# Column sums of squares moved between wider matmuls, in a two-layer transformer kernel

## The chip, the cores and the metric

The kernel runs on one core of a Trainium2 chip. TensorE (PE) does matrix products and writes them to eight banks of PSUM; VectorE (DVE), ScalarE (ACT) and GpSimd (POOL) do the elementwise work; SyncE (SP) issues most DMAs. Each engine has one instruction queue and works through it in order; semaphores tie the queues together. The metric is device microseconds of one execution, as the median of several runs; less is better.

## The reference

Two transformer blocks follow each other on 512 tokens of width 1024, all in fp32. What the change touches is four kinds of normalisation inside the two attention parts, each a sum of squares over features, a root, and a factor for each token:

```
# first block
c_q, c_kv, ... = split(u @ w_in)                     # ranks 256 and 128
q  = rms_norm(c_q, q_norm)  @ w_uq                   # latent attention (mla), 4 heads
kv = rms_norm(c_kv, kv_norm) @ w_ukv
hm = mlstm_chunkwise(silu(conv(m_q)), silu(conv(m_k)), m_v, gates)      # 4 heads of 128
hm = rms_norm(hm, mlstm_norm)                        # per head
mix = concat(mla_out, sigmoid(m_o) * hm) @ w_out
# second block
od = (softmax(q1 k1) - lam * softmax(q2 k2)) @ dv    # differential attention (df), 4 heads of 128
od = rmsnorm(od, subln_g) * (1 - lambda_init)        # per head
of = softmax(qf kf + forget biases) @ fv             # forgetting attention (fx), 8 heads of 64
```

Gated feed-forward layers and further norms stand around these parts and are not touched.

## The kernel before, in words

Everything stays on chip with features on the 128 partitions and the 512 tokens along the free side. Weights arrive as slabs of 128x1024, one DMA each, in one fixed stream. ACT makes a rounded copy of a slab (`w_hi`, by `slab_hi`), DVE the remainder (`w_lo`, by `slab_lo`), and PE multiplies with three matmuls (`three`, L811 to L815: high by high, low by high, high by low). One output tile of 128x512 over width 1024 takes 24 such matmuls, 512 columns wide ("wide" below). The order on each engine is that in which the code is written out. A planner (`plan_psum`) walks the uses of every PSUM bank in order; `claim` makes PE wait, at the first matmul into a bank, until the bank's last user is done.

A sum of squares over features is a matmul too: a 128x128 piece of squares is the weight, a column of ones the moving side, one column comes out ("narrow"). The product is plain fp32, so each of these matmuls leaves two records in the trace. The factor for each token is spread over the partitions by four more fp32 matmuls, 128 columns wide each (`spread`, `head_spread`).

The places of the change, in the order of the program:

- *Rank stage.* After the first values and gates, PE makes the ranks cq0, cq1 and ckv, then the twelve tiles of `DENSE` in the order mq0, mk0, mo0, mq1, ... (L1008). After mq0 stand the sums for cq (8 matmuls) and ckv (4), after mk0 the two spreads. ACT takes the two roots (`root`) before the first convolution, DVE the reciprocals (`inverse_root`) and, after the second convolution, the scaling of the ranks (`ranks_scaled`).
- *mLSTM stage.* The first attention runs four mLSTM heads and then four latent heads, in steps: at each step PE transposes the probabilities of three steps ago, scores the new block, at every second step multiplies with the values, and then does the step's fill from the table `FILLS`. Fills use bank 7 (`STAT_BANK`) in turn. Step 23 fills the expansion qn3, step 24 the sums of all four mLSTM heads (`mlstat`, 16 matmuls), steps 26 to 29 the spreads.
- *Forget-value stage.* The differential attention ends; DVE scales the last context out of bank 5 in two passes (`df_head`, L2576 and L2577). PE multiplies the values `fv` of the forgetting attention in four slabs, two k-blocks each; in each block four token tiles fv0 to fv3 get three matmuls, in banks 3, 4, 5, 6. After the first slab stand the sums of the four differential heads, after the second their spreads. ACT squares the heads into two buffers in turn (L1807), each time waiting until PE has read the buffer, so the squares and the sums alternate.

Of the kernel before, what the change touches and what calls it, by code (L numbers as in the profile page):

```python
# [24 lines left out]
P = 128  # L25
# [143 lines left out]
def eighth(m, step):  # L169
# [4 lines left out]
              16: "qpe2", 17: "qpe3", 19: "kn2", 20: "kn3", 21: "qn2", 23: "qn3"}  # L174
EXPANDED = list(EXPANSIONS.values())
EXPANSION_SLAB = {key: ("exp0", "exp1", "exp2")[(key in ("kn0", "kn1", "kn2", "kn3", "qn0", "qn1")) + 2 * (key in ("qpe2", "qpe3", "qn2", "qn3"))]
                  for key in EXPANDED}
# [5 lines left out]
                   | {ML_STAT: ("mlstat", 0, KD)} | {ML_SPREAD + h: (f"mlnorm{h}", 0, KD) for h in range(ML_H)}  # L183
# [112 lines left out]
def plan_psum(sem):  # L296
# [19 lines left out]
    def fill(key):  # L316
# [10 lines left out]
        elif key == "mlstat":  # L327
            use(("stat", "ml"), STAT_BANK, (sem.stat_ready, NORM_NO["ml"] + 1), (sem.ml_mean, 1))
        elif key[:6] == "mlnorm":
            h = int(key[6])  # L330
            filled = (sem.spread_ready, NORM_NO["ml"] + 1) if h == ML_H - 1 else (sem.ml_spread, h + 1)
            use(("spread", f"ml{h}"), STAT_BANK, filled, (sem.head_normed, h + 1))
        else:
            use(key, STAT_BANK, slab(key), (sem.projected, PROJECTED.index(key) + 1))

    def attention(g):
# [3 lines left out]
        for v in range(units_of(g)):  # L340
# [65 lines left out]
    for t in range(ST):  # L406
        use(f"fv{t}", t + 3, slab("fv", 3), split(f"fv{t}"))
# [34 lines left out]
class Semaphores:  # L442


    def __init__(self, new):
# [73 lines left out]
        self.ml_stat = new("ml_stat")  # L519
# [27 lines left out]
        self.df_stat = new("df_stat")  # L547
# [5 lines left out]
def build(nc, xT, pT_in, pos_in, cols_in, square_in, onehot_in, relb_in, stream, out):  # L553
    scratch = nc.dram_tensor("bias_rows", [DF_H, S], F32, kind="Internal").ap()
    with ExitStack() as ctx:
# [247 lines left out]
        def _(pe):  # L803
# [35 lines left out]
            def features(key, slot, blk, xs):  # L839

                o = claim(key)
                for k, x in enumerate(xs):
                    last = three(o[:, :], slab(0, slot, blk + k), x, k == 0, k == len(xs) - 1)
                return last
# [46 lines left out]
            def stat(name):  # L891

                o = claim(("stat", name))
                if name == "cq":
                    pe.wait_ge(sem.sq_done, SQ0[name] + 2)
                    for i in range(ST):
                        for k in range(2):
                            last = pe.matmul(o[:, i:i + 1], early[:, RANK_SQ[k], i * P:(i + 1) * P], col("one"), start=k == 0, stop=k == 1)
                    last.then_inc(sem.stat_ready, 1)
                    return  # L900
                squares = [early[:, RANK_SQ[2]] if name == "ckv" else t(PROB if name in ("ffn_pre", "pre_2", "mlp_pre_2") else SSUM)]
# [9 lines left out]
                last.then_inc(sem.stat_ready, 1)  # L911

# [95 lines left out]
            for n, name in enumerate(DENSE):  # L1008
                features(name, arrived(name), 0, every).then_inc(sem.slab_used, 1)
                if n == 0:  # L1010
                    stat("cq")
                    stat("ckv")
                elif n == 1:
                    spread("cq")
                    spread("ckv")
                elif n == 8:
# [26 lines left out]
            def head_stats(name, squares, done):  # L1043

                o = claim(("stat", name))
                for h in range(4):
                    pe.wait_ge(sem.sq_done, SQ0[name] + h + 1)
                    for i in range(ST):
                        last = pe.matmul(o[:, h * ST + i:h * ST + i + 1], squares(h)[:, i * P:(i + 1) * P], col("one"), start=True, stop=True)
                    last.then_inc(sem.stat_ready if h == 3 else done, 1)  # L1050
# [28 lines left out]
            def first_fill(key, first, end):  # L1079
# [3 lines left out]
                elif key == "mlstat":  # L1083
                    head_stats("ml", lambda h: early[:, ML_SQ[h]], sem.ml_stat)
# [166 lines left out]
            def df_stats():  # L1251
                head_stats("df", lambda h: t(SQ + h % 2), sem.df_stat)

            def df_spreads():

                pe.wait_ge(sem.rstd_done, NORM_NO["df"] + 1)
                for h in range(DF_H):
                    head_spread("df", h, sem.df_spread)

            for n in range(KD // 2):  # L1260
                slot = arrived("fv", n)
                for k in (2 * n, 2 * n + 1):
                    for i in range(ST):
                        o = claim(f"fv{i}") if k == 0 else bank[uses[f"fv{i}"][0]]
                        x = [part_[:, k, i * P:(i + 1) * P] for part_ in (u_hi, u_lo)]
                        last = three(o[:, :], x, slab(0, slot, (k % 2) * ST, S), k == 0, k == KD - 1)
                last.then_inc(sem.slab_used, 1)
                if n == 0:
                    df_stats()
                elif n == 1:  # L1270
                    df_spreads()
# [114 lines left out]
        def _(act):  # L1386
# [170 lines left out]
            root("cq", Q_RANK)  # L1557
            root("ckv", KV_RANK)

# [14 lines left out]
            for i, name in enumerate(DENSE):  # L1574
# [14 lines left out]
                if n >= 2:  # L1589
# [3 lines left out]
                                     bias=col("conv_b", c)).then_inc(sem.conv_start, 1)  # L1593
                if n:
# [9 lines left out]
            def first_filled(key):  # L1604
# [6 lines left out]
                elif key == "mlstat":  # L1611
# [183 lines left out]
            attention("df", {"df": softmax_exp("df")}, lambda step: None, df_filled)  # L1795

            slab_hi(SLAB0["fv"])
            act.wait_ge(sem.forget_abs, 1)
# [4 lines left out]
            for h in range(DF_H):  # L1803
                act.wait_ge(sem.ctx_scaled, h + 1)
                if h >= 2:
                    act.wait_ge(sem.df_stat, h - 1)
                nc.scalar.activation(t(SQ + h % 2), kept[:, h], ACT.Square).then_inc(sem.sq_done, 1)  # L1807
# [118 lines left out]
        def _(dve):  # L1926
# [340 lines left out]
            inverse_root("cq")  # L2267
            inverse_root("ckv")
# [24 lines left out]
            for i, name in enumerate(DENSE):  # L2293
                if name[1] == "o":
# [3 lines left out]
                    if i < len(DENSE) - 1:  # L2298
                        slab_lo(SLAB0[name] + 1)
                    continue  # L2300
# [8 lines left out]
                dve.wait_ge(sem.conv_start, n + 1)  # L2309
                for d in range(1, TAPS):  # L2310
# [8 lines left out]
                if n == 1:  # L2319
                    ranks_scaled()  # L2320
                elif n == 2:
# [14 lines left out]
            def first_taken(key):  # L2336
                if key[:3] == "qpe":
                    qpe_taken(key)
                elif key == "mlstat":
# [566 lines left out]
```

## Time and profile before

| | us |
|---|---|
| runs | 1374.32, 1368.92, 1373.74; median 1373.74 |
| the profiled execution | 1373.86 |
| its span, from first to last instruction | 1372.1 |
| PE busy, of the span | 1306.8 (95%) |
| mean granted clock of TensorE | 0.987 |

The records of matmuls overlap, since they are pipelined, so a matmul's cost is read from the distance of the starts of two that follow each other, not from its length. The granted clock is a share of full speed: 1.00 is 2.4 GHz, 0.50 is 1.2 GHz. The weight loads stand beside the matmuls as a row of their own (PEld).

### The profile page before, as it was taken

Reading aid. Unit: us, or ns where it says so; the run is one execution under the profiler, and the core shown is the slowest. Engines: PE = TensorE matmul, PEld = TensorE weight load, DVE = VectorE, ACT = ScalarE, POOL = GpSimd, SP = SyncE. Lnnn points to the kernel's source line nnn. Section 1 sums busy time; section 2 is a strip of 40 time slices with the busy share of each in tenths; the row PEclk is TensorE's granted clock in tenths of the full one; section 3 lists DMA queues with packets and bytes.
Section 4 is the critical chain, followed back from the end, with each engine's and each line's share of the span. In section 5 each row is a group of like instructions: output and inputs, shape, how many; then the busy total and the mean of one; then the engine's idle time right before and its main releaser. Section 6 shows DMA issues by size and latency. Waiting matters only on the chain.

```text
span 1372.1 us, 17737 instructions
## 1 busy us (share of the span) xinstructions
PE 1306.8 (95%) x6524; PEld 1101.4 (80%) x6524; DVE 768.7 (56%) x1235; ACT 549.5 (40%) x909; POOL 45.4 (3%) x47
## 2 busy tenths in 40 slices
PE   7999898899999999999999998999899999999996
PEld 6887787798888888888778887788798788888886
DVE  5866566465544444322684886677586622355334
ACT  5646545543322323322553654456442322223221
POOL 4000000000000000000030000000000000000002
PEclk9999999999999999999999999999999999999998
DMA  5222100412233223333223322321312232232322
GB/s 186 68 92 87 32 30 2 138 40 69 92 99 99 92 92 123 108 107 98 86 93 107 108 79 87 102 72 32 107 47 77 81 104 96 91 104 92 108 92 77
DMA packets 36957, 119.94 MB, mean 87 GB/s; under 512 B 4492, under 2 KB 6540, under 8 KB 36896
## 3 DMA queue, kind: packets, MB, share of 16 engines
q1 hardware_dynamic: 36320, 117.46, 26.7%
q0 software_dynamic: 576, 1.65, 0.4%
q8 instruction: 40, 0.66, 0.2%
q14 instruction: 21, 0.17, 0.0%
HBM read 111.74 MB, written 2.11 MB: 83 GB/s over the span
## 4 chain that ended last, share of the span: by engine, by line
PE 73%; DVE 16%; ACT 5%; issue 3%; DMA 2%; POOL 1%; POOLq 0%; SPq 0%; ACTq 0%; DVEq 0%
PE bank L813 23%; PE bank L815 23%; PE bank L814 23%; DVE w_lo L1936 3%; DVE tiles L1936 2%; DVE arena L1936 2%; DMA raw_slab<-in_stream 1%; DVE tiles L1939 1%; ACT w_hi L1395 1%; DVE negmax L2154 1%; DVE probsT L1936 1%; DVE arena L1939 1%; PE bank L961 1%; PE bank L910 1%; ACT arena L1416 1%
## 5 line engine op out<-in xcount | busy, mean ns | idle before, releaser
L1936 DVE TENSOR_TENSOR w_lo<-raw_slab,w_hi 128x1024 fp32r<-128x1024 f32 x198 | 243.1, 1228 | 289.4 <-ACT w_hi L1395 271.6
L813 PE MATMUL bank<-u_hi,w_hi 128*128 128x512 f32 x824 | 324.8, 394 | 6.3 <-DVE w_lo L1936 2.6
L815 PE MATMUL bank<-u_hi,w_lo 128*128 128x512 f32 x824 | 321.9, 391 | 0.0
L814 PE MATMUL bank<-u_lo,w_hi 128*128 128x512 f32 x824 | 321.8, 391 | 0.0
L813 PE MATMUL bank<-arena,w_hi 128*128 128x512 f32 (+1 forms) x692 | 263.2, 380 | 16.0 <-DVE w_lo L1936 7.9
L1395 ACT ACTIVATE w_hi<-raw_slab 128x1024 fp32r<-128x1024 f32 x188 | 198.0, 1053 | 180.9 <-PE bank L815 176.8
L815 PE MATMUL bank<-arena,w_lo 128*128 128x512 f32 (+1 forms) x692 | 260.0, 376 | 0.0
L814 PE MATMUL bank<-arena,w_hi 128*128 128x512 f32 (+1 forms) x692 | 259.9, 376 | 0.0
L813 PEld LDWEIGHTS bank<-u_hi,w_hi 128*128 128x128 f32 x824 | 155.4, 189 | 40.9 <-DVE w_lo L1936 3.5
L815 PEld LDWEIGHTS bank<-u_hi,w_lo 128*128 128x128 f32 x824 | 155.2, 188 | 33.1
L814 PEld LDWEIGHTS bank<-u_lo,w_hi 128*128 128x128 f32 x824 | 155.5, 189 | 30.9
L813 PEld LDWEIGHTS bank<-arena,w_hi 128*128 128x128 f32 x692 | 130.7, 189 | 44.5 <-DVE w_lo L1936 7.1
L815 PEld LDWEIGHTS bank<-arena,w_lo 128*128 128x128 f32 x692 | 130.6, 189 | 23.9
L814 PEld LDWEIGHTS bank<-arena,w_hi 128*128 128x128 f32 x692 | 130.9, 189 | 22.4
L1936 DVE TENSOR_TENSOR tiles<-tiles 128x512 f32<-128x512 f32 (+3 forms) x119 | 82.0, 689 | 34.4 <-ACT tiles L1672 19.9
L1936 DVE TENSOR_TENSOR tiles<-bank,tiles 128x512 f32<-128x512 f32 (+2 forms) x75 | 51.2, 687 | 72.7 <-PE bank L815 70.1
L1936 DVE TENSOR_TENSOR arena<-tiles,arena 128x512 f32 (+4 forms) x85 | 57.1, 674 | 30.3 <-ACT arena L1721 20.5
L1889 ACT ACTIVATE arena<-tiles 128x512 f32 (+1 forms) x32 | 20.2, 632 | 105.8 <-DVE tiles L1936 105.8
L1515 ACT ACTIVATE tiles<-bank,negmax 128x128 f32<-128x128 f32 (+3 forms) x80 | 41.8, 525 | 47.3 <-DVE negmax L2154 43.5
L1496 ACT ACTIVATE probsT<-bank 128x128 fp32r<-128x128 f32 (+1 forms) x80 | 34.8, 435 | 57.8 <-PE bank L961 57.7
L813 PE MATMUL bank<-w_hi,u_hi 128*128 128x512 f32 x96 | 39.9, 416 | 9.9 <-DVE u_lo L1939 8.0
L1721 ACT ACTIVATE arena<-tiles 128x512 f32 (+1 forms) x22 | 13.9, 632 | 83.6 <-DVE tiles L1936 83.6
(258 smaller groups left out, 1552.3 us busy)
## 6 DMA issues: line engine op xcount, KB each, us to landing
raw_slab<-in_stream SPq DMA_DIRECT2D x206, 512.0 KB, 3.4
arena<-arena SPq DMA_DIRECT2D x32, 128.0 KB, 2.3
residual<-in_xT SPq DMA_DIRECT2D x8, 256.0 KB, 8.2
out_hT<-residual SPq DMA_DIRECT2D x16, 128.0 KB, 1.7
arena<-forget_rows SPq DMA_DIRECT2D x8, 128.0 KB, 2.3
tiles<-in_pT POOLq DMA_DIRECT2D x2, 256.0 KB, 3.0
tiles<-bias_rows POOLq DMA_DIRECT2D x1, 512.0 KB, 3.9
early<-in_positions POOLq DMA_DIRECT2D x1, 256.0 KB, 3.6
```

The source lines that it names most:

```text
L813: pe.matmul(o, ws[0], xs[0], start=first, stop=False)
L814: pe.matmul(o, ws[0], xs[1], start=False, stop=False)
L815: return pe.matmul(o, ws[1], xs[0], start=False, stop=last)
L910: last = pe.matmul(o[:, i:i + 1], square_[:, i * P:(i + 1) * P], col("one"), start=n == 0, stop=n == len(squares) - 1)
L961: last = pe.transpose(o[:, j * P:(j + 1) * P], tiles[:, src, j * P:(j + 1) * P], ident)
L1395: nc.scalar.activation(w_hi[:, s % 2], raw[:, s % 2], ACT.Copy).then_inc(sem.slab_hi, 1)
L1496: nc.scalar.activation(transposed(0, v % ST), by_key_tile(o, w), ACT.Copy).then_inc(sem.pT_hi, 1)
L1515: nc.scalar.activation(tiles[:, PROB + exp_slot(a, n, j), 0:w], o[:, 0:w], ACT.Exp, bias=negmax[:, e:e + 1], accum_out=rowsum[:, e:e + 1]) ...
L1721: nc.scalar.activation(arena[:, at(m, it, 2)], t(SQ + m), ACT.Copy).then_inc(sem.hidden_hi, 1)
L1889: nc.scalar.activation(arena[:, at(i, it, 2)], t(SQ + i), ACT.Copy).then_inc(sem.hidden_hi, 1)
L1936: return nc.vector.tensor_tensor(o, a, b, op)
L1939: return nc.vector.scalar_tensor_tensor(o, a, s, b, op0, op1, accum_out=accum_out)
```

## The change

It moves where sums, roots and spreads stand, and changes some buffers:

- Rank stage: the sums stand inside mk0, after each of its eight blocks of three matmuls (two narrow ones for cq after each of the first four, one for ckv after each of the others); the spreads stand inside mo0, after its fourth and sixth block. ACT takes the roots after the start of the second convolution, DVE the reciprocals there, and the scaling of the ranks after mo0.
- mLSTM stage: qn3 fills step 22, the sums of heads 0 and 1 step 23, those of heads 2 and 3 step 24.
- Forget-value stage: ACT squares each differential head into a tile of its own, heads 0 to 2 inside the attention, one step after DVE scaled them, head 3 right after. The sums stand after the first block (two heads), the second and the third; the spreads after the fifth and the sixth, two heads each. fv2 and fv3 change banks (6 and 5). Bank 5 counts as free after DVE's first pass over the context.

The core of the diff:

```diff
-              16: "qpe2", 17: "qpe3", 19: "kn2", 20: "kn3", 21: "qn2", 23: "qn3"}
+              16: "qpe2", 17: "qpe3", 19: "kn2", 20: "kn3", 21: "qn2", 22: "qn3"}
...
-                   | {ML_STAT: ("mlstat", 0, KD)} | {ML_SPREAD + h: (f"mlnorm{h}", 0, KD) for h in range(ML_H)}
+                   | {ML_STAT - 1 + n: (f"mlstat{n}", 0, KD) for n in range(2)} | {ML_SPREAD + h: (f"mlnorm{h}", 0, KD) for h in range(ML_H)}
...
-                free = {"ml": (sem.sq_done, SQ0["ml"] + u // ST + 1), "df": (sem.ctx_scaled, u // ST + 1)}
+                free = {"ml": (sem.sq_done, SQ0["ml"] + u // ST + 1), "df": (sem.ctx_read, u // ST + 1)}
...
-        use(f"fv{t}", t + 3, slab("fv", 3), split(f"fv{t}"))
+        use(f"fv{t}", (3, 4, 6, 5)[t], slab("fv", 3), split(f"fv{t}"))
...
+            def rank_stat(n):
+                name, i = ("cq", n) if n < ST else ("ckv", n - ST)
+                if i == 0:
+                    claim(("stat", name))
+                    pe.wait_ge(sem.sq_done, SQ0[name] + SQUARES[name])
...
+            def rank_spread(k):
+                if k in (3, 5):
+                    spread("cq" if k == 3 else "ckv")
...
-                features(name, arrived(name), 0, every).then_inc(sem.slab_used, 1)
-                if n == 0:
-                    stat("cq")
-                    stat("ckv")
-                elif n == 1:
-                    spread("cq")
-                    spread("ckv")
+                features(name, arrived(name), 0, every, {1: rank_stat, 2: rank_spread}.get(n)).then_inc(sem.slab_used, 1)
...
+                    if k == 0:
+                        df_stat(0)
+                        df_stat(1)
+                    elif k in (1, 2):
+                        df_stat(k + 1)
+                    elif k in (4, 5):
+                        df_spreads(*range(2 * k - 8, 2 * k - 6))
                 last.then_inc(sem.slab_used, 1)
-                if n == 0:
-                    df_stats()
-                elif n == 1:
-                    df_spreads()
...
-            root("cq", Q_RANK)
-            root("ckv", KV_RANK)
...
+                if n == 1:
+                    root("cq", Q_RANK)
+                    root("ckv", KV_RANK)
...
+            def df_square(h):
+                act.wait_ge(sem.ctx_scaled, h + 1)
+                nc.scalar.activation(early[:, MIX_LO + h], kept[:, h], ACT.Square).then_inc(sem.sq_done, 1)
...
+                if n == 1:
+                    inverse_root("cq")
+                    inverse_root("ckv")
...
-                    link(nc.vector.tensor_scalar(kept[:, h], o[:, :], DOWN, CLAMP, ALU.mult, ALU.min))
+                    nc.vector.tensor_scalar(kept[:, h], o[:, :], DOWN, CLAMP, ALU.mult, ALU.min).then_inc(sem.ctx_read, 1)
+                    dve.wait_ge(sem.ctx_read, h + 1)
```

On PE, around mq0's end and mk0's start (mq0 in bank 1, mk0 in bank 2), the queue was:

```order
L815 MATMUL bank1<-u_hi,w_lo 128x512
L898 MATMUL bank7<-cols,early_50 128x1 x8
L910 MATMUL bank4<-cols,early_50 128x1 x4
L813 MATMUL bank2<-u_hi,w_hi 128x512
L814 MATMUL bank2<-u_lo,w_hi 128x512
L815 MATMUL bank2<-u_hi,w_lo 128x512
```

and in the changed kernel:

```order
L816 MATMUL bank1<-u_hi,w_lo 128x512
L814 MATMUL bank2<-u_hi,w_hi 128x512
L815 MATMUL bank2<-u_lo,w_hi 128x512
L816 MATMUL bank2<-u_hi,w_lo 128x512
L918 MATMUL bank7<-cols,early_50 128x1 x2
L814 MATMUL bank2<-u_hi,w_hi 128x512
L815 MATMUL bank2<-u_lo,w_hi 128x512
L816 MATMUL bank2<-u_hi,w_lo 128x512
L918 MATMUL bank7<-cols,early_50 128x1 x2
```

The twelve sums, one run of rows before, are now pairs (later single ones) between mk0's blocks of three.

On ACT, in the same stage (`rstds` are the roots, the first rows on `early` the convolutions' starts and, behind the table load, the sigmoid-weighted unit), before:

```order
L1395 ACTIVATE w_hi<-raw_slab 128x1024
L1424 ACT_TABLE_LOAD
L1424 ACTIVATE rstds<-bank,cols 128x4 x2
L1395 ACTIVATE w_hi<-raw_slab 128x1024
L1592 ACTIVATE early<-tiles,cols 128x512
L1395 ACTIVATE w_hi<-raw_slab 128x1024
L1592 ACTIVATE early<-tiles,cols 128x512
L1565 ACT_TABLE_LOAD
L1565 ACTIVATE early<-early 128x512
```

and in the changed kernel:

```order
L1411 ACTIVATE w_hi<-raw_slab 128x1024 x2
L1605 ACTIVATE early<-tiles,cols 128x512
L1411 ACTIVATE w_hi<-raw_slab 128x1024
L1605 ACTIVATE early<-tiles,cols 128x512
L1440 ACT_TABLE_LOAD
L1440 ACTIVATE rstds<-bank,cols 128x4 x2
L1578 ACT_TABLE_LOAD
L1578 ACTIVATE early<-early 128x512
```

The two roots stand behind both convolution starts now, with their table load, and the next table load right behind them.

On PE in the forget-value stage (fv0 to fv3 in banks 3 to 6; `tiles` and `early` hold the squares), before:

```order
L815 MATMUL bank4<-w_hi,u_lo 128x512
L813 MATMUL bank5<-w_hi,u_hi 128x512
L814 MATMUL bank5<-w_lo,u_hi 128x512
L815 MATMUL bank5<-w_hi,u_lo 128x512
L813 MATMUL bank6<-w_hi,u_hi 128x512
L814 MATMUL bank6<-w_lo,u_hi 128x512
L815 MATMUL bank6<-w_hi,u_lo 128x512
...
L815 MATMUL bank6<-w_hi,u_lo 128x512
L1049 MATMUL bank7<-cols,tiles 128x1 x16
L813 MATMUL bank3<-w_hi,u_hi 128x512
```

and in the changed kernel:

```order
L816 MATMUL bank4<-w_hi,u_lo 128x512
L814 MATMUL bank6<-w_hi,u_hi 128x512
L815 MATMUL bank6<-w_lo,u_hi 128x512
L816 MATMUL bank6<-w_hi,u_lo 128x512
L814 MATMUL bank5<-w_hi,u_hi 128x512
L815 MATMUL bank5<-w_lo,u_hi 128x512
L816 MATMUL bank5<-w_hi,u_lo 128x512
L1054 MATMUL bank7<-cols,early_50 128x1 x8
L814 MATMUL bank3<-w_hi,u_hi 128x512
...
L816 MATMUL bank5<-w_hi,u_lo 128x512
L1054 MATMUL bank7<-cols,early_50 128x1 x4
```

Bank 6 stands ahead of bank 5 in each block, and the run of sixteen sums is cut into eight, four and four, a block apart.

## Rows read from the trace of the kernel before

**Rows 1.** Page, part 1: busy us, share of the span, instructions

```profile
PE 1306.8 (95%) x6524; PEld 1101.4 (80%) x6524; DVE 768.7 (56%) x1235; ACT 549.5 (40%) x909; POOL 45.4 (3%) x47
```

**Rows 2.** Timeline, PE, rank stage: start, us, engine, line, tiles, count [idle <-releaser]

```profile
62.35 1.84 PE L898 MATMUL bank<-cols,early 128*128 128x1 f32 x16
64.05 1.03 PE L910 MATMUL bank<-cols,early 128*128 128x1 f32 x8
66.64 0.80 PE L813 MATMUL bank<-u_hi,w_hi 128*128 128x512 f32 x1 [1.55 <-DVE w_lo L1936]
74.79 1.95 PE L919 MATMUL bank<-square,rstds 128*128 128x128 f32 x16
76.49 0.48 PE L813 MATMUL bank<-u_hi,w_hi 128*128 128x512 f32 x1
```

**Rows 3.** Timeline, ACT and DVE, rank stage

```profile
66.22 0.42 ACT L1424 ACTIVATE rstds<-bank,cols 128x4 f32<-128x4 f32 x2
66.52 0.33 DVE L2017 RECIPROCAL rstds<-rstds 128x4 f32<-128x4 f32 x2
...
76.01 0.80 ACT L1592 ACTIVATE early<-tiles,cols 128x512 f32<-128x512 f32 x1
76.83 1.28 ACT L1565 ACT_TABLE_LOAD   x1
```

**Rows 4.** Windows: length, busy of PE PEld DVE ACT POOL, PEclk, DMA share, GB/s

```profile
66.60:72.20 5.60, 5.56 (x13) 4.46 (x14) 4.22 (x7) 1.69 (x3) 0.00 (x0) 0.51 0.57 187
853.80:857.30 3.50, 3.50 (x11) 2.78 (x11) 2.40 (x5) 2.69 (x4) 0.00 (x0) 0.52 0.30 87
```

**Rows 5.** Timeline, PE: a burst of eight records between wide matmuls

```profile
316.70 0.95 PE L910 MATMUL bank<-cols,tiles 128*128 128x1 f32 x8
317.51 0.49 PE L813 MATMUL bank<-u_hi,w_hi 128*128 128x512 f32 x1
```

**Rows 6.** Timeline, PE, mLSTM stage

```profile
198.50 0.41 PE L961 MATMUL bank<-square,tiles 128*128 128x128 f32 x2
...
201.37 3.73 PE L1049 MATMUL bank<-cols,early 128*128 128x1 f32 x32 [0.37 <-DVE arena L1939]
204.96 0.63 PE L961 MATMUL bank<-square,tiles 128*128 128x128 f32 x3
...
210.45 1.16 PE L1057 MATMUL bank<-square,rstds 128*128 128x128 f32 x8 [0.61 <-DVE rstds L2021]
```

**Rows 7.** Timeline, DVE, mLSTM stage

```profile
195.41 0.68 DVE L1939 SCALAR_TENSOR_TENSOR arena<-bank,arena 128x512 fp32r<-128x512 f32 x1
...
198.27 0.68 DVE L2154 TENSOR_REDUCE negmax<-bank 128x1 f32<-128x512 f32 x1
...
200.62 0.69 DVE L1939 SCALAR_TENSOR_TENSOR arena<-bank,arena 128x512 fp32r<-128x512 f32 x1 [0.74 <-ACT arena L1410]
```

**Rows 8.** Timeline, PE, forget-value stage

```profile
844.43 0.50 PE L813 MATMUL bank<-w_hi,u_hi 128*128 128x512 f32 x1 [1.91 <-DVE early L2577]
...
850.18 3.77 PE L1049 MATMUL bank<-cols,tiles 128*128 128x1 f32 x32 [1.37 <-ACT tiles L1807]
853.81 0.78 PE L813 MATMUL bank<-w_hi,u_hi 128*128 128x512 f32 x1
...
857.30 0.40 PE L815 MATMUL bank<-w_hi,u_lo 128*128 128x512 f32 x1
...
860.97 3.73 PE L1057 MATMUL bank<-square,rstds 128*128 128x128 f32 x32
864.46 0.48 PE L813 MATMUL bank<-w_hi,u_hi 128*128 128x512 f32 x1
```

**Rows 9.** Timeline, DVE, last differential head

```profile
843.22 0.69 DVE L2576 TENSOR_SCALAR early<-bank 128x512 f32<-128x512 f32 x1
843.94 0.43 DVE L2577 TENSOR_SCALAR early<-early 128x512 f32<-128x512 f32 x1
```

**Rows 10.** Waits, ACT: engine, tile, line <- released by: us, times, longest

```profile
ACT tiles L1515 <- DVE negmax L2154: 43.5, 33, 2.8
```

More of the change, by code:

```diff
@@ L843, in features @@
                     last = three(o[:, :], slab(0, slot, blk + k), x, k == 0, k == len(xs) - 1)
+                    if between:
+                        between(k)
                 return last
@@ L893, in stat @@
                 o = claim(("stat", name))
[L894 to L901, printed above, removed]
+                squares = [t(PROB if name in ("ffn_pre", "pre_2", "mlp_pre_2") else SSUM)]
                 if ADDS[name]:
@@ L911, in stat @@
                 last.then_inc(sem.stat_ready, 1)
+            def rank_stat(n):
[3 more added lines that the diff above has]
+                    pe.wait_ge(sem.sq_done, SQ0[name] + SQUARES[name])
+                tiles_ = RANK_SQ[0:2] if name == "cq" else RANK_SQ[2:3]
+                o = bank[uses[("stat", name)][0]]
+                for k, tile in enumerate(tiles_):
+                    last = pe.matmul(o[:, i:i + 1], early[:, tile, i * P:(i + 1) * P], col("one"), start=k == 0, stop=k == len(tiles_) - 1)
+                if i == ST - 1:
+                    last.then_inc(sem.stat_ready, 1)
+            def rank_spread(k):
+                if k in (3, 5):
+                    spread("cq" if k == 3 else "ckv")
             def spread(name):
@@ L1041, in ml_score, with head_stat @@
                       True, True).then_inc(sem.score_ready, 1)
[L1043 to L1050, printed above, removed]
+            def head_stat(name, h, square_, o):
+                pe.wait_ge(sem.sq_done, SQ0[name] + h + 1)
+                for i in range(ST):
+                    last = pe.matmul(o[:, h * ST + i:h * ST + i + 1], square_[:, i * P:(i + 1) * P], col("one"), start=True, stop=True)
+                if h == 3:
+                    last.then_inc(sem.stat_ready, 1)
             def head_spread(name, h, done):
@@ L1249, in _, with df_stat, df_spreads @@
             attention("df", {"df": df_score}, {"df": lambda h, j: pair(VH + j, VL + j, cols_=slice(h * P, (h + 1) * P))})
-            def df_stats():
-                head_stats("df", lambda h: t(SQ + h % 2), sem.df_stat)
-            def df_spreads():
+            def df_stat(h):
+                if h == 0:
+                    claim(("stat", "df"))
+                head_stat("df", h, early[:, MIX_LO + h], bank[uses[("stat", "df")][0]])
+            def df_spreads(*heads):
                 pe.wait_ge(sem.rstd_done, NORM_NO["df"] + 1)
-                for h in range(DF_H):
+                for h in heads:
                     head_spread("df", h, sem.df_spread)
@@ L2299, in _ @@
                         slab_lo(SLAB0[name] + 1)
+                    if name == "mo0":
+                        ranks_scaled()
                     continue
```

42 lines of the change are left out of this document (22 added, 20 removed).

## The prediction, made before the changed kernel ran

> **What bounds the kernel now.** I read the page's busy shares first. TensorE (PE) is busy 95% of a 1372.1 us span, DVE 56%, ACT 40% [rows 1]: what the change is worth is what it does to PE's idle time and clock, and a delay of PE in one stage is carried to the end. Then I read the granted clock by windows and PE's timeline in the three stages that the change touches, and last ACT and DVE there. In each stage PE shows the same: narrow matmuls with idle time beside them, and behind them, in two of the stages, wide matmuls at 0.43 us instead of 0.23. The 0.23 is 16 wide ones from 857.30 to 860.97 [rows 8]; the 0.43 is 13 in 5.60 us, at a granted clock of 0.51, the 1.2 GHz level [rows 4]. A narrow matmul leaves two records in the trace, which I call passes. They take 0.11 us each: 16 from 62.35 to 64.05 [rows 2], 32 from 860.97 to 864.46 [rows 8].
>
> **Rank stage (mq0, mk0, mo0).** Before, 24 passes follow mq0 (62.35 to about 65.1), then PE idles 1.55 us until DVE has converted mk0's slab, at 66.64 [rows 2]. The edit leaves DVE's order ahead of that conversion as it was, so mk0 starts at 66.64 again. The passes stood in a wait that stays: taking them out from there is worth nothing, and between mk0's matmuls they are on the path.
>
> What does a pass cost there? Bursts of 8, 16 and 32 passes cost 0.10 to 0.11 each (8 from 316.70 to 317.51, with the next wide one 0.1 late [rows 5]): nothing fixed that a shorter burst would save. I take 0.11 at the 2.4 GHz level, and 0.21, an estimate by the ratio of 0.43 to 0.23, at the 1.2 GHz level.
>
> And the clock? Before the fall, PE had run narrow passes and then idled; now it idles 4.1 us straight, so I take the fall as it was: 5.6 us at 0.51. In these a block of three wide and four passes takes 3 x 0.43 + 4 x 0.21 = 2.1 us, so 2.6 blocks, 8 wide and 10 passes, fit. The other 16 wide and 14 passes take 3.7 + 1.5. Together 10.8 us, against 8.15 before (66.64 to 74.79 [rows 2]): **+2.65**. The ends: 0 if the clock doesn't fall (24 x 0.23 + 24 x 0.11 = 8.2), +7.2 if it stays low throughout (24 x 0.43 + 24 x 0.21 = 15.4), and -2.6 if it doesn't fall and passes cost nothing.
>
> The Trainium skill (TensorE: Matmul & The Clock Gate, section "Step-by-step: what each phase is for") says that PE draws a weight load ahead, beside the matmul in flight. By that, a pass that stands alone between wide ones could be nearly free, and mk0 would cost what it did. The trace agrees for wide ones, whose loads don't show in the 0.23; no row here has fewer than eight passes between matmuls 512 wide. It is the second rival below.
>
> Then the roots. ACT now takes them after the second convolution's start, so after mk0. In the old trace ACT ends that start 2.0 us after mk0's last wide matmul (76.01 + 0.80, against 74.79); the table load that stood behind it ends at 78.11 [rows 3]. It now loads the root's table, and the sigmoid-weighted unit's table follows. The reciprocal starts 0.30 after the roots (66.22, 66.52 [rows 3]), and the first of two takes some 0.2: PE may spread at about 3.9 us after mk0. It comes there after a last pass pair and 12 wide, 0.2 + 2.8 = 3.0. So **+0.9** of idle that wasn't there; the 16 spread passes cost 1.7 as before [rows 2]. The ends are 0 and +1.5 (if the ACT chain is held a little longer). The later ACT table and DVE's scaling of the ranks are hidden by the rest of mo0, over 4 us of PE work; without that cover the 1.28 us table load would be added.
>
> Stage: **+3.55**.
>
> **mLSTM stage.** The expansion qn3 moves one step ahead, the sums of heads 0 and 1 into the step that it left, heads 2 and 3 stay. All use bank 7. Before, the statistics wait 0.37 us for the split of qn3 (200.62 + 0.69), run 3.6 us to 204.96, and the spread stands at 210.45, behind ACT's gates, tables and root and DVE's reciprocal [rows 6, 7].
>
> After: qn3 can start when qn2's split leaves bank 7, at 195.41 + 0.68 = 196.1 [rows 7]; six wide take 1.4, to 197.5. The step's transpose and 512-column scores (about 5.5 wide) take 1.3, to 198.8. Now the first half wants bank 7, but DVE takes that step's row maximum (0.68) before it splits qn3 (0.69): about 200.4, 1.5 us of idle in which PE's queue is stopped with the next step behind it. Sixteen passes to 202.2, the next step's work (198.50 to 201.37 less its idle, 2.4 [rows 6]) to 204.6, the second half to 206.4. That is 1.4 later than 204.96, and the chain to the spread follows from it; the transposes it begins with get the full clock, which gives 0.1 back: **+1.3**. The 3.6 us of passes are the same number in both. Ends: -0.6 (the 0.61 idle at 210.45 goes and nothing is added) and +2.5 (1.5 idle and 1.8 of passes bring the clock down for the 2.4 us behind them).
>
> **Forget-value stage (fv).** Three edits help here. (a) fv2 now has bank 6, free long before, and fv3 the context's bank 5, which is released after DVE's first pass over it, not its second. Before, both stood behind a wait of 1.91 us that ended at 844.43 [rows 8], 0.06 after the second pass (843.94 + 0.43 [rows 9]). Now fv2's 0.69 us run in the wait, and fv3 starts at 843.22 + 0.69 + 0.06 = 843.97, instead of 845.12: **-1.15**. (b) The squares are made earlier, in memory of their own, so the 1.37 us wait for ACT at 850.18 goes: **-1.37**. Three of the four stand in the differential attention; ACT's exponentials there and in the other heads wait 43.5 us for DVE's maxima [rows 10], which hides 3 x 0.6; without that cover PE would wait up to 1.8. (c) The passes come in bursts of 16, 8 and 8 with 12 wide between, so I take the clock as kept. Before, it was 0.52 from 853.8 to 857.3 [rows 4]: 8 wide took 3.49 [rows 8] instead of 1.84, 1.65 lost, less 0.1 for the first wide one after any burst: **-1.55**. The 64 passes cost what they did. Nothing is late next in this stage: the spreads come 24 wide matmuls, 5.5 us, after the last sum, and roots and reciprocal took 0.42 + 0.33 in the rank stage [rows 3]. Stage: **-4.05**; ends -4.5 (the first wide wait nearly gone) and 0 (attention after it is held elsewhere), with -2.5 if the clock falls all the same.
>
> **Sum.** 3.55 + 1.3 - 4.05 = +0.8. The profiled execution took 1373.86 us (1.76 around the span), 0.12 above the median of the runs, 1373.74: **1374.7 us**.
>
> **Rivals.**
> 1. *Slower: the clock stays at the 1.2 GHz level through mk0*, because passes stand between its wide matmuls, and falls behind the burst pieces of the other stages too. For it: all falls in these stages follow narrow passes with idle time. Against it: the spread burst of 3.49 us brought no fall (the wide one behind it, at 864.46, lasts 0.48, that at 853.81 0.78 [rows 8]). Price: 7.2 + 0.9 + 2.5 - 2.5 = +8.1, 1382.0 us. It decides the sign for good when mk0 takes over about 14 us.
> 2. *Passes between wide matmuls are hidden.* mk0 costs 8.15 as before; 0.9 + 1.3 - 4.05 = -1.85, 1372.0 us. Against it speaks the even 0.11.
> 3. *The fv gain is given back*: the next attention's first scores wait for copied rows or a slab instead of PE. 3.55 + 1.3 = +4.85, 1378.7 us. For it: SP issues the copies of the forget rows in this stage, behind a slab's load. Against it: the chain of ACT and DVE that makes them stands ahead of the sums and isn't lengthened.
>
> **How the numbers follow.** Forecast 0.50 (its own range 1371 to 1378), rival 1 0.15, rival 2 0.15, rival 3 0.12; 0.08 for a gain that no row shows (1366 or so). A measurement of this kernel can tell 0.5% from no change, that is 6.9 us: its runs lie between 1368.92 and 1374.32. Only two thirds of rival 1 lies beyond +6.9, 0.10; beyond -6.9 most of the last case, 0.07; the rest 0.83. The range 1367 to 1381 takes in the forecast, rivals 2 and 3 and part of rival 1, and leaves out about 0.17.
>
> **What would show it.** mk0's first wide matmul at 66.6 after 4 us of idle, mk0 about 10.8 us long, a wait of 0.9 for the reciprocal in mo0; the first mLSTM sums waiting 1.5 us for bank 7, and the spread 1.3 later relative to the step before; in fv one wait of about 0.9 instead of 1.91 and 1.37, and no 0.43 intervals. It is wrong if mk0 starts earlier than now, if passes alone cost under 0.05 or the clock stays down past mk0, or if the stage from fv's first matmul to the next attention's first scores isn't about 4 us shorter.

## The result, and the profile after

The changed kernel takes 1381.22 us (median of 20 runs, 1375.82 to 1386.30), the kernel before in the same sessions 1372.93 (20 runs, 1368.92 to 1378.08). The ratio is 1.0056, with a 95% interval from 1.0044 to 1.0069: 7.7 us slower, 6.0 to 9.5. The middle of that is beyond the 0.5% (6.9 us) that the prediction called measurable, the lower end is not; the median lies just past the upper end of the prediction's range (1381).

The profiled execution took 1386.01 us, one of the slower ones (span 1384.2, mean granted clock 0.978 against 0.987 before). Its rows show where time goes, and lie some 5 us above the median. PE's row of the page, which answers to [rows 1]:

```profile
PE 1317.5 (95%) x6524; PEld 1111.0 (80%) x6524; DVE 768.7 (56%) x1235; ACT 549.8 (40%) x909; POOL 45.5 (3%) x47
```

PE has the same 6524 records and 10.7 us more busy time: in this execution the added time is mostly not waiting, it is matmuls at the lower clock.

*Rank stage* ([rows 2, 3]). PE's timeline: start, us, engine, line, operands, count, and in brackets the idle time before the row and what ended it. Then ACT and DVE.

```profile
66.04 0.80 PE L814 MATMUL bank<-u_hi,w_hi 128*128 128x512 f32 x1 [4.07 <-DVE w_lo L1957]
66.64 0.63 PE L815 MATMUL bank<-u_lo,w_hi 128*128 128x512 f32 x1
67.06 0.63 PE L816 MATMUL bank<-u_hi,w_lo 128*128 128x512 f32 x1
67.49 0.85 PE L918 MATMUL bank<-cols,early 128*128 128x1 f32 x4
68.20 0.77 PE L814 MATMUL bank<-u_hi,w_hi 128*128 128x512 f32 x1
...
79.72 0.77 PE L814 MATMUL bank<-u_hi,w_hi 128*128 128x512 f32 x1
80.29 0.63 PE L815 MATMUL bank<-u_lo,w_hi 128*128 128x512 f32 x1
80.72 0.56 PE L816 MATMUL bank<-u_hi,w_lo 128*128 128x512 f32 x1
81.12 0.28 PE L918 MATMUL bank<-cols,early 128*128 128x1 f32 x2
81.26 0.48 PE L814 MATMUL bank<-u_hi,w_hi 128*128 128x512 f32 x1
...
85.15 1.13 PE L932 MATMUL bank<-square,rstds 128*128 128x128 f32 x8 [0.90 <-DVE rstds L2038]
```

```profile
84.46 0.42 ACT L1440 ACTIVATE rstds<-bank,cols 128x4 f32<-128x4 f32 x2
...
84.82 0.26 DVE L2038 RECIPROCAL rstds<-rstds 128x4 f32<-128x4 f32 x2 [1.13 <-ACT rstds L1440]
```

mk0 starts after 4.07 us of idle, where the 24 passes and 1.55 us of idle stood, and its wide matmuls stand 0.42 to 0.57 apart to the last block. It lasts 15.22 us (66.04 to 81.26), 8.15 before. The wait for the reciprocal is 0.90. The windows, which answer to [rows 4] (length, busy of PE, PEld, DVE, ACT, POOL, granted clock, DMA share, GB/s): all of mk0, the mLSTM stage from the first sums to the spread, the forget-value stage from the first sums to the end of the second.

```profile
66.04:81.26 15.22, 15.22 (x49) 12.93 (x49) 3.84 (x5) 0.82 (x1) 0.00 (x0) 0.51 0.21 69
207.92:222.10 14.18, 13.89 (x78) 13.69 (x78) 3.52 (x11) 6.66 (x13) 0.00 (x0) 0.64 0.11 37
858.14:866.67 8.53, 8.53 (x38) 7.37 (x36) 3.94 (x5) 3.66 (x5) 0.00 (x0) 0.60 0.18 63
```

*mLSTM and forget-value stages* ([rows 6, 8, 9]), PE's timeline, and DVE's two passes over the last context:

```profile
207.92 1.95 PE L1054 MATMUL bank<-cols,early 128*128 128x1 f32 x16 [1.38 <-DVE arena L1960]
209.72 0.41 PE L974 MATMUL bank<-square,tiles 128*128 128x128 f32 x2
...
213.09 3.41 PE L1054 MATMUL bank<-cols,early 128*128 128x1 f32 x16
216.36 0.88 PE L974 MATMUL bank<-square,tiles 128*128 128x128 f32 x3
...
222.10 1.16 PE L1063 MATMUL bank<-square,rstds 128*128 128x128 f32 x8 [0.29 <-DVE rstds L2042]
...
857.32 0.50 PE L814 MATMUL bank<-w_hi,u_hi 128*128 128x512 f32 x1 [0.77 <-DVE early L2598]
...
858.14 2.33 PE L1054 MATMUL bank<-cols,early 128*128 128x1 f32 x16
860.34 0.77 PE L814 MATMUL bank<-w_hi,u_hi 128*128 128x512 f32 x1
```

```profile
856.58 0.69 DVE L2598 TENSOR_SCALAR early<-bank 128x512 f32<-128x512 f32 x1
857.30 0.43 DVE L2600 TENSOR_SCALAR early<-early 128x512 f32<-128x512 f32 x1
```

The first half of the mLSTM sums waits 1.38 us and takes 1.8; the step behind it (209.72 to 213.09) takes 3.4 and the second half 3.27 (213.09 to 216.36), at the low level from 210.8 on. In the forget-value stage one wait of 0.77 stands for the 1.91 and 1.37 of before, and fv3 follows DVE's first pass; but here the clock falls in the first sums (2.2 us for 16), and the wide ones behind are 0.43 apart.

### The profile page after: what moved, and what is told of

The parts are those of the page before. It is cut to its first block, busy times and chain, and to the rows that moved or that the text cites. A ratio compares the mean times of both kernels' runs of the same rounds, so it can differ in the third digit from the quotient of the medians.

```text
span 1384.2 us, 17737 instructions
## 1 busy us (share of the span) xinstructions
PE 1317.5 (95%) x6524; PEld 1111.0 (80%) x6524; DVE 768.7 (56%) x1235; ACT 549.8 (40%) x909; POOL 45.5 (3%) x47
## 4 chain that ended last, share of the span: by engine, by line
PE 75%; DVE 15%; ACT 5%; issue 3%; DMA 1%; POOL 0%; POOLq 0%; SPq 0%; ACTq 0%; DVEq 0%
PE bank L814 24%; PE bank L815 23%; PE bank L816 23%; DVE w_lo L1957 3%; DVE tiles L1957 2%; DVE arena L1957 2%; DVE tiles L1960 1%; ACT w_hi L1411 1%; DMA raw_slab<-in_stream 1%; DVE negmax L2175 1%; DVE probsT L1957 1%; PE bank L974 1%; DVE arena L1960 1%; PE bank L906 1%; PE bank L1054 1%
## 5 line engine op out<-in xcount | busy, mean ns | idle before, releaser
L814 PEld LDWEIGHTS bank<-u_hi,w_hi 128*128 128x128 f32 x824 | 156.4, 190 | 43.5 <-DVE w_lo L1957 6.3
L1531 ACT ACTIVATE tiles<-bank,negmax 128x128 f32<-128x128 f32 (+3 forms) x80 | 41.8, 524 | 45.4 <-DVE negmax L2175 41.6
```

Of the source, the lines that this page charges most:

```text
L814: pe.matmul(o, ws[0], xs[0], start=first, stop=False)
L1531: nc.scalar.activation(tiles[:, PROB + exp_slot(a, n, j), 0:w], o[:, 0:w], ACT.Exp, bias=negmax[:, e:e + 1], accum_out=rowsum[:, e:e + 1]) ...
```

## The experiments

Each ran several times beside the kernel before. Differences are ratios times 1373, with their 95% intervals. Besides the times I compare the length of three stages in the profiles, each between two rows of PE's timeline that all kernels have; in the changed kernel they are these:

```profile
38.61 1.05 PE L932 MATMUL bank<-square,rstds 128*128 128x128 f32 x8
143.84 0.47 PE L814 MATMUL bank<-arena,w_hi 128*128 128x512 f32 x1 [0.64 <-DVE tiles L1957]
199.22 0.48 PE L814 MATMUL bank<-arena,w_hi 128*128 128x512 f32 x1 [1.23 <-DVE u_lo L1957]
240.96 0.41 PE L974 MATMUL bank<-square,tiles 128*128 128x128 f32 x2 [1.39 <-DVE tiles L2193]
840.36 0.50 PE L814 MATMUL bank<-u_hi,w_hi 128*128 128x512 f32 x1 [0.26 <-DVE tiles L1957]
894.86 0.30 PE L974 MATMUL bank<-square,tiles 128*128 128x128 f32 x1 [0.33 <-DVE tiles L2193]
```

Pairwise they give 105.23, 41.74 and 54.50 us. All kernels (bold: the stage's code differs from before in that kernel):

| kernel | ratio to before (interval) | rank | mLSTM | forget-value |
|---|---|---|---|---|
| before | | 96.96 | 37.28 | 55.62 |
| the change | 1.0056 (1.0044 to 1.0069) | **105.23** | **41.74** | **54.50** |
| rank_only | 1.0074 (1.0045 to 1.0103) | **104.01** | 38.85 | 57.22 |
| ml_only | 1.0039 (1.0019 to 1.0058) | 95.93 | **44.72** | 57.23 |
| fv_only | 0.9976 (0.9961 to 0.9991) | 96.79 | 38.86 | **51.35** |
| rank_bunched | 1.0032 (1.0015 to 1.0049) | **100.32** | **43.38** | **51.31** |
| extra_mk0 | 1.0055 (1.0038 to 1.0072) | **103.46** | 37.30 | 55.65 |
| extra_mk1 | 1.0025 (1.0009 to 1.0041) | **99.53** | 37.30 | 55.65 |
| qn3_early | 0.9986 (0.9968 to 1.0005) | 95.95 | **37.16** | 53.98 |
| fv_warm | 0.9958 (0.9944 to 0.9972) | **94.29** | 37.30 | **51.37** |
| after_warm | 1.0009 (0.9994 to 1.0023) | **98.34** | **44.00** | **51.35** |
| ml_warm | 0.9990 (0.9974 to 1.0005) | 96.70 | **37.12** | 58.79 |
| fv_qn3 | 0.9958 (0.9943 to 0.9974) | 96.56 | **37.14** | **51.32** |
| fv_qn3_warm | 0.9970 (0.9954 to 0.9985) | **95.64** | **38.77** | **52.89** |

Stages of unchanged code spread too (rank 95.9 to 97.0, mLSTM 37.3 to 38.9, forget-value 54.0 to 58.8), so one profile of before is not the whole of before.

### The three parts apart, and the rank sums in one piece

rank_only, ml_only and fv_only put one part of the diff each on the kernel before. rank_bunched is the changed kernel with the sums behind mk0's last block:

```diff
-features(name, ..., {1: rank_stat, 2: rank_spread}.get(n))
+features(name, ..., {1: rank_stats, 2: rank_spread}.get(n))
+def rank_stats(k):
+    if k == KD - 1:
+        for n in range(2 * ST):
+            rank_stat(n)
```

Expected of rank_only: 

> Only the rank stage's part of the change, on the kernel before. Theory T (with 24 narrow passes between mk0's wide matmuls the clock stays at the 1.2 GHz level through the whole of mk0): mk0 lasts about 15.2 us as in the changed kernel's profile, against 8.15 before, the wait for the reciprocal in mo0 is 0.9, and the time is the kernel before's +7 to +8.5 us. Rival N (what the changed kernel's profile shows in mk0 is that one execution's state; in most executions the clock comes back after some 5.6 us as the prediction has it): +3.5 us. Rival D (the loss comes mostly from the mLSTM stage's clock and from clock falls later): under +2 us.

Expected of ml_only: 

> Only the mLSTM stage's part of the change: the sums in two halves around a step, the expansion qn3 a step earlier. Theory T: the first half waits some 1.4 us for bank 7 and the step and the second half run at the 1.2 GHz level: +2.5 to +4 us. Rival N (the clock is kept there in most executions): +1.3 us. Rival G (the earlier expansion gives the time back by the spread): within 0.6 us of the kernel before.

Expected of fv_only: 

> Only the forget-value stage's part of the change: banks, early squares, sums between fv's blocks. Theory T: the waits shrink (1.91 and 1.37 us to about 0.8), but the sums between the blocks bring the clock down for part of the stage: -1 to -2.5 us against the kernel before. The prediction's sum: -4.05 us, the clock kept. Rival 3 of the prediction (the gain is given back in the attention behind it): 0.

Expected of rank_bunched: 

> The changed kernel, but the 24 rank passes all behind mk0's last block, none between its blocks. Theory T (passes between the wide matmuls keep the clock down): mk0 starts after the same 4 us of idle, at the 1.2 GHz level, and the clock comes back inside it; 24 wide take 8 to 8.5 us and the passes 2.7 behind them: 10.5 to 11.2 instead of 15.2, so 4 to 4.7 us faster than the changed kernel, about +4 us against the kernel before. Rival U (the 4 us of idle ahead of mk0 keep the clock down, whatever stands between its matmuls): all 24 wide at 0.43, mk0 and the passes 14 to 15 us, no more than 1 us faster than the changed kernel.

Measured: rank_only 1381.64 us (6 runs; +10.2, from +6.2 to +14.1), ml_only 1379.23 (12 runs; +5.4, +2.6 to +8.0), fv_only 1369.04 (11 runs; -3.3, -5.4 to -1.2), rank_bunched 1377.53 (12 runs; +4.4, +2.1 to +6.7).

In rank_only's profile mk0 lasts 13.99 us (66.61 to 80.60); its distances fall from 0.43 to 0.23 only after 78.58. That is a little shorter than Theory T's 15.2; the time's interval takes in T's +7 to +8.5 and leaves out rivals N (+3.5) and D (under +2), which fall. ml_only's median is above the 4 us that Theory T allowed, and its interval leaves out rivals N (+1.3) and G (within 0.6). Its profile says why: the clock is at half speed from 199.6, late in the first half of the sums, to past the second, and the whole step and the second half lie in it (window of 12 us, columns as above):

```profile
200.00:212.00 12.00, 12.00 (x58) 12.00 (x58) 2.49 (x6) 4.54 (x8) 0.00 (x0) 0.50 0.14 44
```

fv_only's interval takes in the prediction's -4.05, and also a part of Theory T's -1 to -2.5; the profile decides between them, with the clock kept:

```profile
845.10:855.00 9.90, 9.86 (x60) 8.69 (x60) 5.89 (x8) 5.61 (x6) 0.00 (x0) 1.00 0.21 64
```

So the fall in the changed kernel's own profile of that stage is not the rule. Five of seven profiles with this code keep the clock there (51.3 to 51.4 us), two don't (52.89 and 54.50). Theory T was too pessimistic on this part, and the prediction's rival 3 (the gain given back, 0 us) falls by the time.

rank_bunched tells theories T and U apart: after the same 4.08 us of idle, with nothing between the wide matmuls, mk0 is done in 7.2 us at a mean clock of 0.76, against 15.2 with passes between. It was not the idle time alone. Its first lines:

```profile
65.52 0.50 PE L814 MATMUL bank<-u_hi,w_hi 128*128 128x512 f32 x1 [4.08 <-DVE w_lo L1962]
...
72.71 2.73 PE L918 MATMUL bank<-cols,early 128*128 128x1 f32 x24
...
76.33 0.39 PE L815 MATMUL bank<-u_lo,w_hi 128*128 128x512 f32 x1
76.56 0.54 PE L816 MATMUL bank<-u_hi,w_lo 128*128 128x512 f32 x1
76.89 0.63 PE L814 MATMUL bank<-u_hi,w_hi 128*128 128x512 f32 x1
```

mk0 and the passes take 9.8 us (65.52 to 75.30), but then the clock falls a second time at 76.6, in mo0, with no idle time ahead of it: as far as the rows show, 24 passes in a row were enough in this execution. The stage is 4.9 us shorter than in the changed kernel, and 3.8 longer than the mean of the profiles with the old code (96.48). By the ratios the time is 3.3 us under the changed kernel's, somewhat less than T's 4 to 4.7 and more than U's 1.

### Useless passes in a kernel that is otherwise the one before

```diff
+                    if extra:
+                        if k < KD - 1:
+                            narrow(extra, k)
+            def narrow(key, k):
+                o = claim(key)
+                for n in range(2 if k < 5 else 1):
+                    pe.matmul(o[:, n:n + 1], early[:, RANK_SQ[0], n * P:(n + 1) * P], col("one"), start=True, stop=True)
-features(name, arrived(name), 0, every)
+features(name, arrived(name), 0, every, DENSE[n + 1] if n == 4 else None)   # extra_mk1; n == 1: extra_mk0
```

Expected of extra_mk1: 

> The kernel before, with 24 narrow passes of no use (4 behind each of the first five blocks, 2 behind two more, into the bank of mo1) between the wide matmuls of mk1, a later dense projection that stands at the 2.4 GHz level without idle time on either side. Theory K (passes between wide matmuls only keep the clock from rising again once it has fallen): the clock stays up, the 24 passes cost 24 x 0.11 = 2.6 us, mk1 lasts 5.5 + 2.6 = 8.1. Theory B (they bring it down by themselves): mk1 or the matmuls behind it run at the 1.2 GHz level for some 4 us or more, 2 us or more on top: +4.6 to +8. Rival H (a pass alone between wide ones is hidden): under +1.5.

Expected of extra_mk0: 

> The kernel before, with the same 24 useless passes between the wide matmuls of mk0; the real sums stay ahead of mk0, so that PE idles 1.5 us there, not 4. Theory T (passes between the wide matmuls keep a low clock low): mk0 starts at the 1.2 GHz level as in the kernel before and stays there, some 15 us instead of 8.15: +6.5 to +7.2. Rival U (in the changed kernel it was the 4 us of idle that kept the clock down so long): the clock comes back after some 5.6 us and mk0 lasts about 10.8: +2.7.

Measured: extra_mk1 1377.06 us (+3.4, +1.2 to +5.6), extra_mk0 1381.29 (+7.6, +5.2 to +9.9). The same 24 passes cost twice as much in mk0 as in mk1. In extra_mk1 the clock stays up (window of the passes' blocks; it is 1.00 on to 140 us), and four passes add 0.45 to a block (1.14 from 90.16 to 91.30, less 3 x 0.23):

```profile
90.16:95.05 4.89, 4.89 (x30) 4.24 (x29) 3.85 (x6) 1.44 (x3) 0.00 (x0) 1.00 0.31 107
```

```profile
90.16 0.47 PE L813 MATMUL bank<-u_hi,w_hi 128*128 128x512 f32 x1
...
90.94 0.50 PE L853 MATMUL bank<-cols,early 128*128 128x1 f32 x4
91.30 0.47 PE L813 MATMUL bank<-u_hi,w_hi 128*128 128x512 f32 x1
```

Theory K holds: these passes between wide matmuls don't bring the clock down; each costs 0.11. The time alone would leave theory B's lower end (+4.6) open; the clock rules it out for this execution. Rival H, the hidden pass, falls by the 0.45; its +1.5 lies just inside the interval of the time. In extra_mk0 the idle is 1.5 us as in the kernel before, and still the clock is down through all of mk0 but its first block:

```profile
65.40:80.10 14.70, 14.68 (x48) 12.59 (x49) 4.20 (x7) 1.67 (x3) 0.00 (x0) 0.54 0.21 71
```

14.7 us, against 8.15 without the passes between: T's price, and rival U (10.8) falls for good.

### The halves of the mLSTM sums

qn3_early has one number of the diff (`23: "qn3"` becomes `22: "qn3"`), the sums together in step 24. ml_warm is ml_only with six useless wide matmuls in the wait for bank 7:

```diff
 elif key == "mlstat0":
+    ahead = claim(("pT", *unit_at("first", ML_STAT - LAG_T)))
+    for n in range(6):
+        pe.matmul(ahead[:, :], u_hi[:, n % 4, 0:P], u_hi[:, n % 4], start=True, stop=True)
     claim(("stat", "ml"))
```

Expected of qn3_early: 

> The kernel before with one edit of the mLSTM part: qn3's expansion a step earlier, all 32 passes of the sums still together in their step. Theory S (the part costs because the sums stand in two halves around a step, which keeps the clock down from the first half to past the second): without the halves the stage is as before, 0 to -0.8 us for the smaller wait for bank 7; time within 1 us of the kernel before. Rival E (the earlier expansion itself delays the step through DVE, which splits it ahead of that step's maxima): +1.5 us or more, and idle time of PE in the step between.

Expected of ml_warm: 

> The mLSTM part alone, with six wide matmuls of no use (into the bank of the next step's transposes) in the 1.38 us in which PE waits for bank 7 ahead of the first half of the sums. Theory S2 (that wait and the half behind it bring the clock down, and the second half comes before it is back up): without the idle the clock stays up through the step and the second half; the spread comes 4 to 6 us earlier than in the mLSTM part alone, time 1373.5 to 1375. Rival Q (the two halves bring it down on their own): less than 2 us gained.

Measured: qn3_early 1370.26 us (-1.9, -4.4 to +0.7), ml_warm 1372.99 (-1.4, -3.6 to +0.7). Theory S holds, though the median lies somewhat lower than it said: the earlier expansion costs nothing (rival E's +1.5 falls), its stage is 37.16, and the wait ahead of the sums is gone. The halves make the cost, and in ml_warm they stop making it once the idle time is filled: 6.2 us less than ml_only by the medians, at full clock:

```profile
199.80:205.60 5.80, 5.80 (x53) 5.80 (x53) 3.03 (x8) 1.89 (x6) 0.00 (x0) 1.00 0.00 0
```

S2 holds and Q falls. ml_warm is also the prediction's own case, the halves with the clock kept. Its sums end 14.50 us after the stage's first row (205.63 - 191.13; before 204.96 - 191.91 = 13.05), 1.45 later where 1.4 was forecast, and the spread (211.02) stands 1.35 later where 1.3 was forecast:

```profile
203.93 1.84 PE L1048 MATMUL bank<-cols,early 128*128 128x1 f32 x16
205.63 0.53 PE L962 MATMUL bank<-square,tiles 128*128 128x128 f32 x3
...
211.02 1.91 PE L1057 MATMUL bank<-square,rstds 128*128 128x128 f32 x8 [2.08 <-DVE rstds L2034]
```

Behind the spread shorter waits for DVE give that back (the next is 1.07 instead of 1.88): the stage is 37.12, as before (37.28).

### The idle time ahead of mk0, and kernels that combine

fv_warm is fv_only, after_warm the changed kernel, each with useless wide matmuls ahead of mk0, into mk0's own bank:

```diff
 for n, name in enumerate(DENSE):
+    if n == 1:
+        for x in every[0:6]:           # after_warm: 17 of them
+            pe.matmul(claim(name)[:, :], x[0][:, 0:P], x[0], start=True, stop=True)
```

fv_qn3 is fv_only with qn3 in step 22; fv_qn3_warm the same with the six.

Expected of fv_warm: 

> The forget-value part alone, and six wide matmuls of no use ahead of mk0 (into mk0's own bank, before its first block overwrites it), which fill most of the 1.5 us in which PE waits for mk0's slab. Theory I (the idle time behind the passes is what brings the clock down there): mk0 runs at the 2.4 GHz level, 5.5 us instead of 8.15, and the time is 2.0 to 2.7 us below that of the forget-value part alone (1369.0). Rival P (the passes ahead of the idle are enough): the six run at either level, mk0 still has 0.43 us intervals, and the time is within 1 us of 1369.0.

Expected of after_warm: 

> The changed kernel with 17 wide matmuls of no use ahead of mk0 (into mk0's own bank, before its first block overwrites it); 17 x 0.23 = 3.9 us of them fill the 4.07 us in which PE waits for mk0's slab. All else is the changed kernel, the passes between mk0's matmuls too. Theory T (the idle brings the clock down, the passes between then only keep it down, and at the 2.4 GHz level they cost 0.11 each): mk0 lasts 24 x 0.23 + 24 x 0.11 = 8.2 us instead of 15.2, and the time is 6 to 7.5 us below the changed kernel's: about 1374.5. Rival B (the passes in mk0 bring the clock down by themselves, once nothing but them stands there): mk0 still has 0.43 us intervals over most of its length, less than 3 us gained.

Expected of fv_qn3: 

> The forget-value part and the earlier expansion of qn3, the sums of the mLSTM heads still together, the rank sums still ahead of mk0. If the two add up: 1369.0 - 0 to 3 us, 1366 to 1369. If the profiled place of the clock's falls, not the edits, made either of them look good: 1370 to 1373.

Expected of fv_qn3_warm: 

> The same with the six wide matmuls of no use ahead of mk0. Theory I (mk0 then runs at the 2.4 GHz level): 2 to 2.7 us below the kernel without them, about 1364 to 1367. If the time is the same, what mk0 gains is given back later.

Measured: fv_warm 1368.53 us, after_warm 1375.45, fv_qn3 1366.61 (5 runs), fv_qn3_warm 1368.82.

after_warm is the sharpest test of the rank stage. The passes stand between mk0's matmuls as in the changed kernel, and mk0 takes 8.25 us (65.19 to 73.44), half of 15.22:

```profile
60.90 4.01 PE L1024 MATMUL bank<-u_hi 128*128 128x512 f32 x17
65.19 0.50 PE L814 MATMUL bank<-u_hi,w_hi 128*128 128x512 f32 x1 [0.28 <-DVE w_lo L1960]
...
65.99 0.50 PE L918 MATMUL bank<-cols,early 128*128 128x1 f32 x4
66.35 0.48 PE L814 MATMUL bank<-u_hi,w_hi 128*128 128x512 f32 x1
```

```profile
65.20:73.40 8.20, 8.20 (x48) 7.17 (x48) 3.83 (x5) 0.81 (x1) 0.00 (x0) 1.00 0.38 128
```

The time is 5.8 us below the changed kernel by the medians, 6.5 by the ratios: about what T said, and B (under 3) falls. It takes both: idle time or a run of passes that brings the clock down, and passes between the wide matmuls, which kept it there for all or most of mk0.

Ahead of mk0 in the order of before, filling the idle helps less surely. In fv_warm's profile mk0 runs at full clock behind the six and the stage is 94.29. In that of fv_qn3_warm the clock fell at 65.0, 0.2 us into the first of the six, which stand right behind the 24 passes without idle time; the six took 2.53 us:

```profile
63.92 1.03 PE L909 MATMUL bank<-cols,early 128*128 128x1 f32 x8
64.82 2.74 PE L1010 MATMUL bank<-u_hi 128*128 128x512 f32 x6
67.35 0.63 PE L812 MATMUL bank<-u_hi,w_hi 128*128 128x512 f32 x1
```

So theory I and rival P each describe one of two executions. By time, fv_warm (0.9958) against fv_only (0.9976) and fv_qn3_warm (0.9970) against fv_qn3 (0.9958) point in opposite directions within their intervals: no gain from the six is shown.

fv_qn3, in its five runs, beats both kernels: 0.9958 of before (5.8 us, 3.6 to 7.8), 14.6 us below the changed kernel by the medians. It keeps of the change only the forget-value part and the earlier qn3, and has no useless work. Its median lies within what was expected if the two add up.

## Where the prediction held and where it failed, point by point

- **mk0's start: right.** 66.04 after 4.07 us of idle, 66.6 and 4.1 forecast. Taking the passes out of a wait that stays gave nothing.
- **The wait in mo0: right**, 0.90 for 0.9, along the chain of ACT's roots and DVE's reciprocal that was worked out.
- **The price of a pass: right** at both levels. 0.11 at 2.4 GHz (extra_mk1); at 1.2 GHz a block of three wide and four passes takes 2.13 us (67.49 to 69.62), 2.1 forecast. One of the rows that it read the 0.11 from (860.97 to 864.46) holds spreads 128 columns wide, not narrow matmuls; the 32 narrow passes from 201.37 to 204.96 [rows 6] give the same. By the Trainium skill (TensorE: Matmul & The Clock Gate, section "Step-by-step: what each phase is for") weight loads are drawn ahead beside the matmul in flight. Rival 2 had passes between wide matmuls nearly free by that; extra_mk1 has 0.45 for four, so for these the measurement decides against it.
- **The clock in mk0: wrong, and the step that failed.** The prediction took the low stretch as 5.6 us long, as in [rows 4], and let the other 16 wide matmuls and 14 passes run at the high level: 10.8 us. It was 15.2 in the changed kernel and 14.0 in rank_only. The 5.6 us had been read where nothing stood between the wide matmuls, and in one execution (mk0 lasts 7.2 to 8.2 us in the six profiles with the old code); extra_mk0, rank_bunched and after_warm show together that the passes between are what made the difference. The term was +2.65 and should have been the "low throughout" end, +7.2, which was worked out and given to rival 1. Over the profiles the stage is 8.1 us longer (104.62, mean of the two with this code, against 96.48, mean of the six with the old), 3.55 forecast.
- **mLSTM stage: the wait right (1.38 for 1.5), the clock wrong.** The term of +1.3 took it as kept; in all four profiles that have the halves and nothing in the wait it fell. The fall itself is not new, its length is: before, the clock is down behind the sums for 3.3 us, in the changed kernel for 10.2. Windows inside the two stretches, the kernel before first:

```profile
205.40:208.60 3.20, 3.20 (x15) 3.20 (x15) 0.00 (x0) 2.92 (x4) 0.00 (x0) 0.50 0.14 50
210.90:221.00 10.10, 10.10 (x48) 10.10 (x47) 2.48 (x6) 4.63 (x8) 0.00 (x0) 0.50 0.16 52
```

Nor does +1.3 last where the clock is kept: ml_warm has the later spread and no longer stage. Even the upper end, +2.5, counted only the step behind the first half, not that the second half runs low too (3.27 us instead of 1.7) and the matmuls behind it. Measured 43.5 (mean of four) against 37.8 (mean of the six with the old code): +5.6.
- **Forget-value stage: right.** The wait of 0.77 (0.9 forecast), the wait for the squares gone, the clock kept in five of seven profiles (not in the changed kernel's own). Mean 52.0 of seven against 56.3 of seven with the old code: -4.3, forecast -4.05. ACT's waits for the maxima, [rows 10], still covered the squares: 41.6 us in the changed kernel.
- **The sum.** 8.1 + 5.6 - 4.3 = 9.4 by the profiles, 7.7 (6.0 to 9.5) by the runs; forecast 0.8. By the profiles two terms, both missed by the clock, 4.6 and 4.3 us too small, make all of the miss. The mean granted clock of every run points the same way: 0.983 over the 20 runs of the changed kernel, 0.985 to 0.987 over those of the kernel before in the three sessions of the experiments. At 11 us for 0.01, the slope among the 20, that is 2.6 to 3.9 us (an estimate), where the forecast had the clock gain 1.55. So over all runs the clock makes 4 to 5.5 of the 6.9 us missed, and the rest is not pinned down. The three parts' times alone add to 12.3 (10.2 + 5.4 - 3.3); their intervals are wide enough for 7.7, and nothing more is claimed of the difference.
- **The rivals.** Rival 1 came, at 8.1 forecast against 7.7, in mk0 for its stated reason, and in part in the mLSTM stage. Its total is nearer than its terms, which is luck: by the profiles the mLSTM stage lost 5.6 where it had 2.5, and the forget-value stage gained 4.3 where it had 2.5. Its "against" leaned on a burst of 128-column spreads that brought no fall. That was no witness for narrow sums: in these three stages single-column passes, idle time or both stood at each fall.

## What to carry to other kernels

Before moving short matmuls out of a wait and between long ones, ask at which clock the long ones run there. A low stretch that ends by itself among wide matmuls need not end with narrow ones between them: the price of 24 passes was 2.6 us at full clock and about 7 in a stretch that began low. A wait in front of such a stretch can cost more than its length, as the 1.38 us in the mLSTM stage did; taking the wait away (a gain in the forget-value part, no loss in qn3_early) was worth more than splitting the work around it.

## What the runs showed of the hardware that was not expected

- A busy PE did not raise its clock: PE was busy 15.22 of 15.22 us of mk0 by its records, at a granted clock of 0.51. The Trainium skill (TensorE: Matmul & The Clock Gate, section "What's actually happening") says that the low level is the default and activity releases it. The wide matmuls of rank_bunched agree (up again inside mk0 behind the same idle); the busy share of a row doesn't tell whether it will happen.
- The clock can fall without idle time: behind 24 passes in a row in rank_bunched (at 76.6 us) and in fv_qn3_warm (at 65.0 us), while 24 passes spread over blocks of wide matmuls in extra_mk1 left it at 1.00.
- The same code falls in one execution and not in another (forget-value stage: 51.3 us five times, 52.89 and 54.50 once each). One profile of a kernel tells the places where a fall can come, not how often it does.
